# The second feed-forward run in blocks of tiles inside the rounds of the sparse attention, with bf16 weights streamed from DRAM

## What was changed

The second feed-forward is no longer a stage of its own. Its 17 tiles are cut into blocks of 2, 3, 3, 3, 3 and 3 tiles, and the steps of a block ("tr" transposes and modulation, "f" one of 22 chunks of gate and up, "dq" a quarter of the down projection, "ds" to "ys" the norm and the store) are a fifth stream of the attention's rounds, from the round in which its tiles are ready. The last block runs behind the last round. The steps are interleaved by weights given per kind, no more by number. The tiles are taken in another order, tiles 0 and 1 get a constant mask and neither indexer scores nor a search. The feed-forward steps take their turns in the same two PSUM pairs; its down weights come in quarters of 256 columns. Its weights are cast once to bf16 in DRAM, by DMAs on GpSimd's queue in the second half and at the end of the first feed-forward, and each block streams them from there through a ring of 5 slots of 128x1024, on SyncE's queue. Silu is made from tanh on ACT and two operations on DVE. In the attention's score matmuls the two 64-row halves now alternate. Working tiles are single where they were double (TW, NB, OT), and the sample's key tiles share space with the prompt's.

```diff
-    "f2gu": [22, 128, 2048], "f2d": [DFF, D], "ln3g": [1, D], "ln3b": [1, D],
+    "f2gu": [22, 128, 2048], "f2d": [4, 128, 22 * 256], "ln3g": [1, D], "ln3b": [1, D],
...
+F2_CASTS = NFC + 4
...
+        def cast(e, i):
+            dst, src = (c.F2GU[i], A["f2gu"][i]) if i < NFC else (c.F2D[i - NFC], A["f2d"][i - NFC])
+            e.dma_start(out=dst, in_=src).then_inc(*hit("sw_f2", i, 16))
...
+                if st[0] == "f" and st[1] == 1 and st[3] == 1:
+                    cast(e, st[2])
+                if st[0] == "d" and 2 <= st[1] < 6:
+                    cast(e, NFC + st[1] - 2)
...
-TILES = [1, 3, 5, 7, 9, 11, 13, 15, 16, 14, 12, 10, 8, 6, 4, 2, 0]
...
+SEQ = [2, 16, 3, 4, 5, 6, 7, 8, 9, 10, 11, 12, 13, 14, 15]
+ATT = [0, 1] + SEQ
+BLK = [[0, 1], [2, 16, 3], [4, 5, 6], [7, 8, 9], [10, 11, 12], [13, 14, 15]]
+NSR = len(SEQ)
+NRING = 5
+XL_LEAD = 8
+NGR = (NFC + 3) // 4
...
+WEIGHT = {"X": 8, "Xe": 8, "b0": 6, "bk": 4, "b9": 4, "Q": 12, "V": 5, "F": 1, "T": 3, "W": 40, "C": 1, "N": 1, "A": 1, "S": 1,
+          "xl": 1, "tr": 8, "f": 27, "dq": 74, "dl": 1, "ds": 1, "dc": 1, "dn": 1, "da": 1, "ys": 1}
...
+def rounds(streams, out):
+
+    live = [[list(st), 0, 0.0, float(sum(WEIGHT[s[0]] for s in st))] for st in streams if st]
+    while any(k < len(st) for st, k, w, total in live):
+        x = min((x for x in live if x[1] < len(x[0]) and opened(x[0][x[1]], out)), key=lambda x: (x[2] + 0.5 * WEIGHT[x[0][x[1]][0]]) / x[3])
+        out.append(x[0][x[1]])
+        out += [("xl", b) for b, tiles in enumerate(BLK) if out[-1] == ("S", tiles[-1])]
+        x[2] += WEIGHT[x[0][x[1]][0]]
+        x[1] += 1
+
+
+def opened(step, out):
+
+    return step[0] != "tr" or (("xl", step[1]) in out and len(out) - out.index(("xl", step[1])) > XL_LEAD)
+
+
+CHAIN = (("F", 0), ("T", 1), ("W", 2), ("C", 3), ("N", 3), ("A", 4), ("S", 5))
...
+def ffn_stream():
+
+    out = []
+    for b, tiles in enumerate(BLK):
+        st = [("tr", b, j) for j in range(len(tiles))]
+        after = []
+        if b > 0:
+            after = [[(k, b - 1, j) for k in ("ds", "dc", "dn", "da", "ys")] for j in range(len(BLK[b - 1]))]
+        for f in range(NFC):
+            st.append(("f", b, f))
+            if after and f % 3 == 1:
+                st += after.pop(0)
+            if f == 17:
+                st.append(("dl", b))
+        st += [("dq", b, q) for q in range(4)]
+        if b == len(BLK) - 1:
+            st += [(k, b, j) for k in ("ds", "dc", "dn", "da", "ys") for j in range(len(tiles))]
+        out.append(st)
+    return out
+
+
+def spread(steps, n):
+
+    total = float(sum(WEIGHT[s[0]] for s in steps))
+    out, w = [[] for _ in range(n)], 0.0
+    for s in steps:
+        out[min(n - 1, int(n * w / total))].append(s)
+        w += WEIGHT[s[0]]
+    return out
+
+
+FFN_ROUNDS = [(2, 5), (7, 3), (10, 3), (13, 3), (16, 2)]
...
+    stream = ffn_stream()
+    late = stream[-2][-2:]
+    ffn = [[] for _ in range(NSR + 3)]
+    for (r0, n), st in zip(FFN_ROUNDS, stream[:-2] + [stream[-2][:-2]]):
+        for i, part in enumerate(spread(st, n)):
+            ffn[r0 + i] += part
     order = []
-    for r in range(NT + 4):
+    for r in range(NSR + 3):
         streams = []
-        if r < NT:
-            t = TILES[r]
+        if r < NSR:
+            t = SEQ[r]
             streams.append([("X", t, ci, i) for ci in range(len(key_chunks(t))) for i in range(4)] + [("Xe", t)])
-        if 0 <= r - 1 < NT:
-            t = TILES[r - 1]
-            streams.append([("b0", t)] + ([("bk", t, k) for k in range(9)] if t >= 2 else []))
-        if 0 <= r - 2 < NT:
-            t = TILES[r - 2]
-            streams.append(([("bk", t, k) for k in range(9, NIT)] if t >= 2 else []) + [("b9", t)])
-        streams.append(att[r])
-        order += rounds(streams)
-    return units, order
+        if 0 <= r - 1 < NSR:
+            t = SEQ[r - 1]
+            streams.append([("b0", t)] + [("bk", t, k) for k in range(9)])
+        if 0 <= r - 2 < NSR:
+            t = SEQ[r - 2]
+            streams.append([("bk", t, k) for k in range(9, NIT)] + [("b9", t)])
+        rounds(streams + [att[r], ffn[r]], order)
+    rounds([body[starts[-1]:], late], order)
+    return units, order + stream[-1]
...
+        TD = sb("TD", [128, 3, D])
+        TW = sb("TW", [128, D])
+        TMP = sb("TMP", [128, D])
...
-        IKR = [sb("IKR%d" % i, [128, 4, 512], BF16) for i in range(2)]
-        KR = [sb("KR%d" % i, [128, 2, 2, 4, 128], BF16) for i in range(2)]
-        VR = [sb("VR%d" % i, [128, 4, 8, 65], BF16) for i in range(3)]
+        IKR = [KT[:, 8 + 4 * i:12 + 4 * i, :, :].rearrange("p b a n -> p b (a n)") for i in range(2)]
+        KR = [KT[:, 4 + 4 * i:8 + 4 * i, :, :] for i in range(3)]
+        VR = [V[:, 4 + 4 * i:8 + 4 * i, :, :] for i in range(3)]
...
+        RING = [sb("RING%d" % i, [128, 1024], BF16) for i in range(NRING)]
+        xmT = sb("xmT", [128, 8, 384], BF16)
+        H = sb("H", [128, NFC, 384], BF16)
+        S = [sb("S%d" % i, [128, 384]) for i in range(2)]
...
+                elif s[0] == "f":
+                    fno[s[1:]] = len(fno)
+                    taken.append(("g_h", s[1:]))
+                elif s[0] == "dq":
+                    taken.append(("g_dy", s[1:]))
...
+            ring = {"next": 0, "free": NRING - 1, "open": -1}
+
+            def pump():
+                while ring["next"] < len(items) and ring["next"] <= ring["free"]:
+                    i = ring["next"]
+                    k = items[i]
+                    if k[0] == "xl" and k[1] > ring["open"]:
+                        return
+                    if i >= NRING:
+                        e.wait_ge(*at(*used(items[i - NRING])))
+                    dst, sem = RING[i % NRING], "g_r%d" % (i % NRING)
+                    if k[0] == "xl":
+                        t = BLK[k[1]][k[2]]
+                        e.wait_ge(*at("c_ns", wno[t]))
+                        e.dma_start(out=dst[:], in_=rows_of(c.NS2, t)).then_inc(*hit(sem, i, 16))
+                    elif k[0] == "wd":
+                        q, g = k[2:]
+                        n = 256 * min(4, NFC - 4 * g)
+                        e.dma_start(out=dst[:, 0:n], in_=c.F2D[q][:, 1024 * g:1024 * g + n]).then_inc(*hit(sem, i, 16))
+                    else:
+                        o = 0 if k[0] == "wg" else 1024
+                        e.dma_start(out=dst[:], in_=c.F2GU[k[2]][:, o:o + 1024]).then_inc(*hit(sem, i, 16))
+                    ring["next"] += 1
+
+            def consumed(k):
+                ring["free"] = max(ring["free"], inum[k] + NRING)
+                pump()
+
             e.dma_start(out=POW2[:], in_=A["pow2"]).then_inc(*hit("c_p2", 0, 16))
+            qload(e, 0)
+            qload(e, 1)
             kv = [0]
...
+            e.wait_ge(*at("sw_f2", F2_CASTS - 1))
...
+                elif k == "S":
+                    t = s[1]
+                    i = wno[t]
+                    e.wait_ge(*at("c_nb", i))
+                    e.dma_start(out=rows_of(c.NS2, t), in_=NB[:]).then_inc(*hit("c_ns", i, 16))
+                    e.wait_ge(*at("c_x", i))
+                    e.dma_start(out=rows_of(c.XS2, t), in_=TW[:]).then_inc(*hit("c_xs", i, 16))
+                    if t == 16:
+                        sample_gates(e, 1)
+                elif k == "xl":
+                    ring["open"] = s[1]
+                    pump()
+                elif k == "tr":
+                    consumed(("xl",) + s[1:])
+                elif k == "f":
+                    consumed(("wg",) + s[1:])
+                    consumed(("wu",) + s[1:])
+                elif k == "dq":
+                    for i in range(NGR):
+                        consumed(("wd",) + s[1:] + (i,))
+                elif k == "dl":
+                    b = s[1]
+                    for j, t in enumerate(BLK[b]):
+                        e.wait_ge(*at("c_xs", wno[t]))
+                        p = [a for a in range(b) if j < len(BLK[a])]
+                        if p:
+                            e.wait_ge(*at("g_ys%d" % j, p[-1]))
+                        e.dma_start(out=TD[:, j, :], in_=rows_of(c.XS2, t)).then_inc(*hit("g_td%d" % j, b, 16))
+                elif k == "ys":
+                    b, j = s[1:]
+                    e.wait_ge(*at("g_x", (b, j)))
+                    e.dma_start(out=rows_of(A["y"], BLK[b][j]), in_=TD[:, j, :]).then_inc(*hit("g_ys%d" % j, b, 16))
+
+        def sample_gates(e, i):
+            if i == 1:
...
-                            rows = slice(64 * par, 64 * par + 64)
                             e.matmul(bank[:, par, :], lhsT=mask, rhs=NB4[:].rearrange("p a b -> p (a b)"), start=True, stop=True)
-                            for i in range(4):
+                        for i in range(4):
+                            for par in range(2):
+                                rows = slice(64 * par, 64 * par + 64)
```

(113 more changed lines are left out.)

706 lines of the change are left out of this document (367 added, 339 removed).

## The program it belongs to

```python
def encoder_layer(x, c, w_cond, b_cond, f1_gate, ..., past):
    mod = jnp.einsum('bd,de->be', jax.nn.silu(c), w_cond) + b_cond
    sh1, sc1, gt1, sh2, sc2, gt2, sh3, sc3, gt3 = jnp.split(mod, 9, axis=-1)
    x = post_norm(x, swiglu(modulate(x, sh1, sc1), f1_gate, f1_up, f1_down), 1.0 + gt1, 0.5, ln1_g, ln1_b)
    h = modulate(x, sh2, sc2)
    rq, rk, rv, rg, aq, ak, av, iq, ik, iw = mixer_inputs(h, pos, w_in)
    ret_s, o_ret = retention_prompt(rq, rk, rv)          # or retention_chunk with a state (sample)
    o_att = dsa_prompt(aq, ak, av, iq, ik, iw)            # or dsa_attend over the cache (sample)
    o_ret = (head_norm(o_ret) * jax.nn.silu(rg)).reshape(B, T, RET_WIDTH)
    mixed = jnp.concatenate([o_ret, o_att.reshape(B, T, ATT_WIDTH)], axis=-1)
    x = post_norm(x, jnp.einsum('btm,md->btd', mixed, w_out), 1.0 + gt2, 1.0, ln2_g, ln2_b)
    x = post_norm(x, swiglu(modulate(x, sh3, sc3), f2_gate, f2_up, f2_down), 1.0 + gt3, 0.5, ln3_g, ln3_b)
    return x, (ak, av, ik, ret_s)

def dsa_attend(q, iq, iw, qpos, k, v, ik, topk):          # topk = 256
    s = jnp.einsum('bqhd,bsd->bqhs', iq, ik) * (IDX_DH ** -0.5)
    index_score = jnp.einsum('bqh,bqhs->bqs', iw, jax.nn.relu(s))
    limit = (qpos // CHUNK + 1) * CHUNK                   # CHUNK = 64
    index_score = jnp.where(admissible[None], index_score, NEG)
    _, idx = lax.top_k(index_score, topk)
    ...                                                   # softmax attention over the chosen keys

def swiglu(h, w_gate, w_up, w_down):
    return jnp.einsum('btf,fd->btd', jax.nn.silu(h @ w_gate) * (h @ w_up), w_down)
```

## Baseline

| | |
|---|---|
| time, median of 3 runs | 2557.71 us (2554.95 to 2621.45) |
| profiled execution, span of the slowest core | 2555.5 us (cores 2518.2 to 2555.5) |
| mean granted TensorE clock of that core | 0.840 |
| PE busy | 2019.5 us (79%) |
| DVE busy | 993.6 us (39%) |
| ACT busy | 927.7 us (36%) |
| POOL busy | 899.8 us (35%) |
| DMA | 262.91 MB, mean 103 GB/s |

### Its profile

The page is one execution under the profiler, slowest core; times in us unless marked ns, Lnnn a source line. Parts: engine busy times, 40 slices in busy tenths (PEclk is TensorE's granted clock), DMA queues, the critical chain, the costliest instruction groups (busy, mean ns, idle before and its releaser), DMA issues.

```text
span 2555.5 us, 41913 instructions; the slowest of 8 cores (2518.2 to 2555.5 us)
## 1 busy us (share of the span) xinstructions
PE 2019.5 (79%) x13091; PEld 994.1 (39%) x13091; DVE 993.6 (39%) x1856; ACT 927.7 (36%) x1571; POOL 899.8 (35%) x1498
## 2 busy tenths in 40 slices
PE   1999999975588888436777878888755399999997
PEld 1545444432244444102233335533322155444443
DVE  0312431123244444237676664155432232253224
ACT  1221421111244444236676763366543121131111
POOL 1001441125266665345543432144453200152015
PEclk9999999988799999656677785565666599999999
DMA  9577468774688897521111125700011656534403
GB/s 169 90 125 122 114 129 143 122 166 130 139 183 186 177 181 141 105 71 50 37 50 50 33 58 123 146 32 32 28 46 48 163 103 114 90 120 107 75 17 100
DMA packets 215077, 262.91 MB, mean 103 GB/s; under 512 B 119871, under 2 KB 148292, under 8 KB 213582
## 3 DMA queue, kind: packets, MB, share of 16 engines
q0 software_dynamic: 54896, 112.75, 28.8%
q1 hardware_dynamic: 159966, 147.48, 19.7%
HBM read 302.65 MB, written 76.56 MB: 148 GB/s over the span
## 4 chain that ended last, share of the span: by engine, by line
PE 51%; POOL 11%; issue 10%; DVE 9%; DMA 8%; ACT 6%; SPq 4%; DVEq 0%; POOLq 0%; ACTq 0%
PE p_pA L653 13%; PE p_pB L659 12%; PE p_Gb L923 6%; PE p_pY L705 5%; PE p_P L1626 3%; DMA s_XR<-xin 2%; PE p_P L1562 2%; PE p_P L1564 2%; DMA s_BIG<-w_condP 2%; POOL s_XO L397 2%; ACT s_JA L1645 2%; POOL s_T L395 1%; PE p_Yc L1502 1%; ACT s_E L1652 1%; POOL s_T L1850 1%
## 5 line engine op out<-in xcount | busy, mean ns | idle before, releaser
L705 PE MATMUL p_pY<-s_WD,s_H 128*128 128x512 bf16 x1496 | 329.1, 381 | 17.4 <-DVE s_T L574 14.0
L558 DVE TENSOR_TENSOR s_H<-s_S,p_pB 128x512 bf16<-128x512 f32 (+1 forms) x220 | 133.3, 607 | 531.1 <-PE p_pB L659 521.2
L488 ACT ACTIVATE s_S<-p_pA 128x512 f32<-128x512 f32 (+1 forms) x220 | 117.2, 534 | 521.6 <-PE p_pA L653 521.6
L1722 DVE TENSOR_SCALAR_CACHE_REDUCE s_JD<-s_I,s_BS 128x256 bf16<-128x256 f32 (+14 forms) x270 | 235.9, 874 | 164.1 <-POOL s_BS L1816 154.9
L1645 ACT ACTIVATE s_JA<-s_I,s_BS 128x256 bf16<-128x256 f32 (+14 forms) x270 | 222.0, 822 | 136.8 <-POOL s_BS L1816 91.0
L1652 ACT ACTIVATE s_E<-p_P 128x1024 bf16<-128x1024 f32 x153 | 155.7, 1018 | 224.3 <-PE p_P L1564 153.7
L1562 PE MATMUL p_P<-s_NB,s_M 128*128 128x512 bf16 x272 | 139.9, 514 | 105.5 <-DVE s_M L1736 35.0
L705 PEld LDWEIGHTS p_pY<-s_WD,s_H 128*128 128x128 bf16 x1496 | 145.9, 98 | 193.1 <-issue 23.2
L653 PE MATMUL p_pA<-s_BIG 128*128 128x512 bf16 (+1 forms) x880 | 185.6, 355 | 9.6 <-ACT s_S L488 3.3
L653 PE MATMUL p_pA<-s_xmT,s_RING 128*128 128x512 bf16 (+1 forms) x880 | 181.4, 349 | 6.1 <-ACT s_xmT L465 4.3
L659 PE MATMUL p_pB<-s_BIG 128*128 128x512 bf16 (+1 forms) x880 | 181.3, 349 | 0.0
(11 more groups left out here) (203 smaller groups left out, 3089.6 us busy)
## 6 DMA issues: line engine op xcount, KB each, us to landing
s_BIG<-f1gu POOLq DMA_DIRECT2D x44, 512.0 KB, 7.4
s_RING<-f2gu POOLq DMA_DIRECT2D x44, 512.0 KB, 6.3
s_BIG<-w_condP POOLq DMA_DIRECT2D x36, 512.0 KB, 9.5
ct_scratch<-s_PO SPq DMA_DIRECT2D x40, 256.0 KB, 6.5
s_XR<-xin SPq DMA_DIRECT2D x17, 512.0 KB, 7.1
n_scratch<-s_NB SPq DMA_DIRECT2D x34, 256.0 KB, 2.3
xs_scratch<-s_XO SPq DMA_DIRECT2D x17, 512.0 KB, 3.6
s_TAB<-k_rtab SPq DMA_DIRECT2D x17, 512.0 KB, 6.9
```

The lines of the kernel that those rows point to most:

```text
L488: e.activation(out=S[m % 2][:, 0:sn], in_=pA[m % 2][:, 0:sn], func=AF.Silu).then_inc(*hit(s + "_s", m))
L558: e.tensor_tensor(out=H[:, st[2], s0:s0 + sn], in0=S[m % 2][:, 0:sn], in1=pB[m % 2][:, 0:sn], op=ALU.mult).then_inc(*hit(s + "_h", m))
L705: ins = e.matmul(pY[half][:, :], lhsT=H[:, f, l0:l0 + 128], rhs=WD[:, f, half * 512:(half + 1) * 512], start=(f == 0), stop=(f == NFC - 1))
L1722: e.tensor_scalar(out=JD[:, 0:nk - na], in0=I[r % 3][:, na:nk], scalar1=BS[r % 3][:, 3:4], scalar2=None, op0=ALU.is_gt, op1=ALU.add, accum ...
```

## Timing with the edit

The kernel now needs 6.1% more time.

The changed kernel took 2709.08 us (median of 4 runs, 2706.92 to 2723.32); over the kernel before the ratio is 1.0609, with a 95% interval of 1.0581 to 1.0637. The time lies outside the predicted range, and on the other side.

What follows compares the result with a forecast made beforehand. TensorE was taken as the bound of both the attention and the feed-forward. From 2558 us, merging took off 405 and the cast copies added 50, giving about 2200 us, 8 times in 10 between 2090 and 2340.

Steps and rivals of the forecast that it cites:

- the merged stage, which was to save 405 us: Attention and second feed-forward merged: 1071 us, less 20, plus 40, makes 1090 us in place of 1495.
- the cast copies ahead of it, which were to cost 50 us: First feed-forward: 17.3 MB of bf16 copies take 113 us of all DMA engines, of which 50 us are added.
- The mis-sized term: In and behind the first feed-forward, the free DMA share hides perhaps half of the copies' 113 us.
- The work at full clock, 916 us: TensorE's matmul work at full clock: 447 us in the attention and 469 in the feed-forward.
- The alternating halves and the two tiles without scores: Attention: alternating score matmul halves and the missing scores of two tiles may take off 20 us.
- TensorE is the bound of the attention: Attention: TensorE busy for 688 of 1000 us at clock 0.65, no other engine for more than 521 us.
- The clock near full: Merged stage: the denser matmul stream keeps TensorE's clock near full, taken as 0.95.
- TensorE busy for 90% of the stretch: Merged stage: TensorE 90% busy at clock 0.95, so 916 / 0.855 = 1071 us.
- The new form as dear as the old: Second feed-forward: 469 us of work, from 474 of 495 us busy at 0.99, carried over into the merged stage.
- SyncE's wait: Merged stage: SyncE's in-order queue waits for stores behind GpSimd; with the last block ending alone, 40 us added.
- The feed-forward fills the gaps: Merged stage: the feed-forward's matmuls depend on nothing in the search and fill the attention's TensorE gaps.
- The way to the other side: Merged stage: shared order and 5-slot ring starve TensorE, clock 0.65, 1515 us plus 80 of casts, 2660 total; slower: 0.03.

## Looking back

### Why the prediction was wrong

The prediction was 2200 us, between 2090 and 2340; the kernel took 2709. Of the 509 us between them, 442 lie in the merged stage, which was to save 405 us and costs 37, and nearly all of the rest in the cast copies ahead of it, which were to cost 50 us and cost 100 to 110.

**The main cause of the 150 us is the cast copies ahead of the changed stage.** The prediction said that the 17.3 MB of copies need 113 us of all DMA engines, that idle DMA time in and behind the first feed-forward hides half of it, and that 50 us remain. The bytes were right (with the copies that queue moved 130.06 MB in place of 112.75), the hiding was not. With the 26 copies alone added to the kernel before, it took 2669.83 us, 4.2% more (3.9 to 4.5%), and with 2 copies left of 26 the changed kernel fell from 2709.08 to 2608.95 us. So the copies cost 100 to 110 us, nearly all of the 113. The mis-sized term is the share that idle DMA time hides. From 345 to 495 us the DMA engines were busy for 0.84 of the time before, from 495 to 640 us for only 0.56; with the copies alone added the two windows show 0.85 and 1.02 (no idle time left), and TensorE's busy time in the first fell from 144 to 122 us at a clock of 0.90 instead of 0.98. The idle time was behind the chunk loop, and the 22 copies of gate and up stand inside it, one per chunk, in the same queue as that stage's own weights. The landing of those weights went from 7.4 to 17.2 us, the loop grew from 173 to 242 us, and TensorE came late to the down projection of the last eight tiles, which is where the idle DMA time lay. The 4 copies of the down weights were issued in the down projection of the first nine tiles and made it 130 us long in place of 90: the loads of the residual rows, on another queue, slowed from 7.1 to 12.1 us. The Trainium skill, "DMA: Bandwidth & Descriptors", section "Issuing engines are not separate DMA queues", says that DMAs of SyncE, ScalarE and GpSimd share the same 16 engines and interleave; the two landing times, on GpSimd's and SyncE's queue, agree with it.

**The merged stage was to save 405 us and costs 37.** From the last projection matmul to the end it took 1555 us, against 1518 for the attention and the feed-forward before. In order, the steps of that term:

*The work at full clock, 916 us.* Right for the kernel before: 921 us by its windows. The alternating halves and the two tiles without scores were to take off 20 us; with them it is 849 (856 in the kernel whose records are complete), so the work fell by 65 to 72.

*TensorE is the bound of the attention, so less or denser TensorE work means less time.* This premise failed. With the feed-forward's blocks put behind the attention, the attention's matmuls kept TensorE busy for 544 us in place of 670, and from the last projection matmul to its own last matmul it took 960 us in place of 964. Its other engines' order and buffers changed with it, so a gain could be hidden by a loss there; but TensorE's busy time alone did not set the length.

*The clock near full.* Partly right: it is 0.82 over the stretch, above the 0.65 of the attention before but not the 0.95 assumed. Before, over attention and feed-forward together and weighted by busy time, it was 921 / 1167 = 0.79, so the gain is 0.03.

*TensorE busy for 90% of the stretch.* This step failed, and carries most of the error. It was busy for 1035 of 1555 us, 67%; 520 us are idle where some 107 were assumed. Placed one behind the other, the attention took 960 us (964 before) and the feed-forward in blocks 797 us (554 before, with the 39 us from the attention's last matmul to the first gate matmul), together 1757 us. Interleaving then hid 202 us. So -4 + 243 - 202 = +37 us: the overlap is real, and the dearer form of the feed-forward eats all of it.

*The new form as dear as the old.* The prediction took over 469 us of work from the stage as it stood, where each weight slot served 8 or 9 tiles and TensorE was idle for 22 us in 515. In blocks of 3 tiles it is idle for 224 us in 797 and its clock is 0.85 instead of 0.98. 104 us of the 797 come from one place, shown by moving that one step: a tile's store stands ahead of the next weight loads in SyncE's queue and waits for a norm chain of 9.5 us through VectorE, ScalarE and GpSimd, longer than the ring of 5 slots lasts. With the store 3 chunks later, the waits for the stream fell from 115.5 to 31.6 us and the blocks took 693 us. Another 54 us are the start of each block: transposes, each waiting for VectorE to empty the one PSUM tile (PSUM is the memory that matmuls write to) that they share (32.0 us), and the last modulated tile (21.9 us). In the old stage the transposes stood among the gate matmuls, and TensorE waited there for little but the first rows (28.7 us). The prediction had named SyncE's wait and put 40 us on it and the lone end of the last block together, on top of an otherwise unchanged stage.

*The feed-forward fills the gaps because it depends on nothing in the search.* True of its data, not of its place. Each engine runs its steps in one fixed order, and the scores, the output projection and the feed-forward share two PSUM pairs. The changed kernel at 1911 us (start, us, engine):

```profile
1911.52 1.23 DVE L1961 SCALAR_TENSOR_TENSOR s_TW<-s_TW,s_TMP 128x1024 f32<-128x1024 f32 x1 [0.17 <-DVE s_TMP L1957]
...
1911.60 2.76 PE L1804 MATMUL p_P<-s_xmT,s_RING 128*128 128x384 bf16 x16 [0.86 <-DVE s_TMP L1957]
1912.85 1.29 DVE L1964 BATCH_NORM_STATS2 s_st<-s_TW 128x6 f32<-128x512 f32 x2
...
1914.82 0.95 DVE L1925 TENSOR_SCALAR_CACHE_REDUCE s_JD<-s_I,s_BS 128x704 bf16<-128x704 f32 x1
...
1915.69 1.28 DVE L2031 BATCH_NORM_STATS2 s_std<-s_TD 128x6 f32<-128x512 f32 x2
...
1917.64 1.23 DVE L1894 TENSOR_SCALAR s_R<-p_P 128x1024 bf16<-128x1024 f32 x1
...
1919.01 0.61 PE L1675 MATMUL p_P<-s_IKT,s_iqT 64*128 64x512 bf16 x2 [4.65 <-DVE s_R L1894]
...
1921.31 0.55 DVE L1998 SCALAR_TENSOR_TENSOR s_H<-s_S,p_P 128x384 bf16<-128x384 f32 x1 [0.17 <-DVE s_S L1994]
```

VectorE owes TensorE a PSUM pair (it copies the indexer scores out at 1917.64), but a residual, the statistics of one norm, a search step and the statistics of another norm stand ahead in its order. TensorE waits 4.65 us. The feed-forward could not have filled this gap: the other pair still holds its chunk of 1911.60, which VectorE reads last at 1921.31. With 2 search steps per tile in place of 18, the stretch fell by 160 us, from 1555 to 1395, though TensorE does nothing in a search. With no weights streamed it fell by only 58 us (2645.69 us in all), so late weights are the lesser part once the blocks are interleaved.

**The way to the other side** that was named, a clock of 0.65 throughout and 2660 us, came near the time by another road: the clock did rise (0.82), late weights were the smaller part (58 us), and the idle time grew. That its 2660 us lies 49 us from the time is luck.

**What stays open.** With 2 search steps per tile TensorE still idles for 406 us in 1395. That trace names many small waits for the readers of the PSUM pairs and, early in the stage, three long ones (33 us for the prompt's V rows, 21 for the retention's rows, 19 for the first normalised rows); no run here takes these away one by one. The kernel before was not run with fewer search steps, so how much of the 160 us the search costs an attention that is not interleaved is not shown. Nor was a kernel tried with both the late store and the interleaving, or with more PSUM pairs.

### What to carry to other kernels

Before two stages are merged, run the second one alone in the form that it must take for it (smaller blocks, weights streamed anew for each): here that form cost 243 us, more than the 202 us that the overlap then hid. And before an engine is called the bound of a stage in which it is busy for 69% of the time, take some of its work away: here 126 us less of it left the attention as long as it was. A copy made ahead of time is free only where the DMA engines are idle at that moment: issued where their share was 0.84, one copy per chunk ahead of the next weights, the copies cost nearly their full length although the share was 0.56 soon after. In a queue that serves in order, a store that waits for a long chain belongs behind the loads that feed the busiest engine, by at least the length of that chain; here 3 chunks were worth 104 us.

### What the runs showed of the hardware

The attention's score matmuls use 64 of 128 rows. Before, four of one half came in a row, then four of the other; now the halves alternate. Before:

```profile
L1564 PE MATMUL p_P<-s_qT,s_KT 64*128 64x128 bf16 x1096 | 141.3, 268 | 0.0
```

In the kernel with the blocks behind the attention, whose attention ran at nearly the clock of before (0.69 against 0.65), the same 1096 matmuls took

```profile
L1715 PE MATMUL p_P<-s_qT,s_KT 64*128 64x128 bf16 x1096 | 68.7, 261 | 0.0
```

68.7 us of busy time against 141.3 us, about half. The Trainium skill, "TensorE: Matmul & The Clock Gate", "Part 3: Packing small matmuls", says that matmuls placed in different row groups of the array overlap; this trace agrees. The prediction had 20 us for this and the left-out scores together; the halves alone are worth some 64 us of TensorE's busy time at equal clock (141.3 x 0.65 / 0.69 = 133, less 68.7), though the attention got no shorter by it.

From 200 to 300 us, ahead of the copies, cores 6 and 7 of the changed kernel were granted a clock of 0.81 while TensorE was busy for 98 and 99 us of 100; the other six, on the same program, had 1.00. Cores 4 and 5, on the same die, were among the six. It made these two cores 17 us late at the first down projection. No run here says why, and the comparison of whole kernels does not rest on it: the copies alone made the last projection matmul 114 us late on a core without it.
